# The key norms' row made by a store to DRAM and a broadcast read, in place of a diagonal matrix and TensorE

## The diff under test

The row goes through DRAM. After rounding query step 6, ScalarE issues a store of `key_rstd` to a DRAM tensor in key order; after rounding step 11 it waits for that store and issues a read of the 1,024 values into all partitions. The diagonal matrix, its product and the copies are gone, and the readers wait for the read. The matmul of the first direct scores no longer waits for the row.

```diff
-SPREAD_AT = (8, 10)
-DIAG_AT = 6
+STATS_OUT_AT, STATS_IN_AT = 6, 11
+    key_stats = nc.dram_tensor("key_stats", [1, NKT, P], F32, kind="Internal").ap()
-    key_rstd = at("key_rstd", 3.1875, [P, NKT])
+    key_stat = at("key_stat", 3.1875, [P, 1, NKT])
+    key_rstd = key_stat[:, 0, :]
-    diag = at("rstd_diag", 162, [P, NKT, P])
-            def take_rstd_row(half):
-                act.wait_ge(rstd_ps, half + 1)
-                nc.scalar.activation(rstd_row[:, half * BANK:(half + 1) * BANK], bank(psB, 3), ACT.Copy).then_inc(rstd_row_ready, 1)
+            def store_key_stats():
+                act.wait_ge(key_rstd_ready, 2)
+                act.dma_start(key_stats.rearrange("s m p -> p s m"), key_stat[:], allow_slow_non_contiguous=True).then_inc(key_stats_stored, 16)
+
+            def load_key_rows():
+                act.wait_ge(key_stats_stored, 16)
+                act.dma_start(rstd_row[:], key_stats[0].rearrange("m p -> (m p)").unsqueeze(0).broadcast_to((P, S))).then_inc(rstd_row_loaded, 16)
...
-                if e in (SPREAD_AT[0] + 2, SPREAD_AT[1] + 2):
-                    take_rstd_row(e // (SPREAD_AT[1] + 2))
+                if e == STATS_OUT_AT:
+                    store_key_stats()
+                if e == STATS_IN_AT:
+                    load_key_rows()
...
             def take_direct(m):
                 dve.wait_ge(d_ps, m + 1)
                 if m == 0:
-                    dve.wait_ge(rstd_row_ready, 2)
+                    dve.wait_ge(rstd_row_loaded, 16)
...
-            def make_diag():
-                dve.wait_ge(key_rstd_ready, 2)
-                dve.wait_ge(ident_loaded, 16)
-                for m in range(NKT):
-                    last = nc.vector.tensor_scalar(diag[:, m, :], ident[:], key_rstd[:, m:m + 1], None, ALU.mult)
-                last.then_inc(diag_ready, 1)
...
-                if e == DIAG_AT:
-                    make_diag()
...
                 if m == 0:
-                    pe.wait_ge(rstd_row_ready, 2)
+                    pe.wait_ge(key_ssq_ready, 1)
...
-            def spread_rstd(half):
-
-                if half == 0:
-                    pe.wait_ge(diag_ready, 1)
-                else:
-                    pe.wait_ge(rstd_row_ready, 1)
-                nc.tensor.matmul(bank(psB, 3), ones[:], diag[:, 4 * half:4 * half + 4, :].rearrange("p m t -> p (m t)"), start=True, stop=True).then_inc(rstd_ps, 1)
...
-                if e in SPREAD_AT:
-                    spread_rstd(SPREAD_AT.index(e))
```

More of the change, by code:

```diff
@@ L278, in build_program @@
     sq_ready, sq_added, key_ssq_ps = sem("sq_ready"), sem("sq_added"), sem("key_ssq_ps")
-    key_ssq_ready, key_rstd_ready, diag_ready, rstd_ps, rstd_row_ready = sem("key_ssq_ready"), sem("key_rstd_ready"), sem("diag_ready"), sem("rstd_ps"), sem("rstd_row_ready")
+    key_ssq_ready, key_rstd_ready, key_stats_stored, rstd_row_loaded = sem("key_ssq_ready"), sem("key_rstd_ready"), sem("key_stats_stored"), sem("rstd_row_loaded")
     q_by_act, q_by_dve, qT_ps, qT_by_act, qT_by_dve = sem("q_by_act"), sem("q_by_dve"), sem("qT_ps"), sem("qT_by_act"), sem("qT_by_dve")
@@ L1346, in scale_h @@
                 if k == RAW_K:
-                    pool.wait_ge(rstd_row_ready, 2)
+                    pool.wait_ge(rstd_row_loaded, 16)
                 pool.wait_ge(xs_loaded[xs_slot(k)], 16 * xs_use(k))
@@ L1374, in _ @@
             pool.wait_ge(key_ssq_ready, 1)
-            rsqrt_mean(key_rstd[:], key_ssq[:], D, key_rstd_ready)
+            rsqrt_mean(key_rstd, key_ssq[:], D, key_rstd_ready)
             for u in range(UNITS - 1):
```

## What the kernel has to compute

```python
mod = silu(c) @ ada_w + ada_b
shift, scale, gate = split(mod, 3)
h = rmsnorm(x, norm_g) * (1.0 + scale) + shift        # rmsnorm: x * rsqrt(mean(x*x) + EPS) * g
q, k, v, gate_v = split(h @ w_in)                     # 8 heads, 2 maps each, dk 128, dv 256
s = q @ k.T - slope * dist                            # causal
p = softmax(s)
o = (p[map 0] - lam * p[map 1]) @ v
o = rmsnorm(o, subln_g) * (1 - lam_init) * silu(gate_v)
x = x + gate * (o @ w_out)
return rmsnorm(x, final_g)
```

## The kernel as it stood

| | before |
|---|---|
| time, median of 3 | 681.75 us |
| profiled execution | 679.93 us |
| its slowest core, span | 678.1 us |
| spans of the 8 cores | 671.2 to 678.1 us |
| TensorE busy | 643.6 us (95%) |
| VectorE busy | 548.6 us (81%) |
| ScalarE busy | 397.8 us (59%) |
| GpSimd busy | 79.8 us (12%) |
| granted clock, mean | 0.992 of 2.4 GHz |
| DMA traffic | 165.62 MB, mean 244 GB/s |
| load of query weights, 512 KB: issue to landing, median of 32 | 6.4 us |
| load of `vector_cols`, 32 KB, at the start: issue to landing | 1.9 us |
| first reader of `rstd_row` (L1018) starts at | 236.0 us |

### Profiler output for the unedited kernel

One profiled execution on the slowest core, in us unless ns is written; L12 is line 12 of the kernel. 1 busy time (PEld: TensorE's weight loads), 2 busy tenths in 40 slices (PEclk: granted clock), 3 DMA queues, 4 the chain that ended last, 5 costly groups with the idle time before them and its releaser, 6 DMA issues.

```text
span 678.1 us, 8990 instructions; the slowest of 8 cores (671.2 to 678.1 us)
## 1 busy us (share of the span) xinstructions
PE 643.6 (95%) x3344; PEld 544.1 (80%) x3344; DVE 548.6 (81%) x651; ACT 397.8 (59%) x585; POOL 79.8 (12%) x68
## 2 busy tenths in 40 slices
PE   5999999999999999899999998999999999999994
PEld 2888788888877667788899887888999999997882
DVE  3889898999997786588868999875568887787985
ACT  3444446344556544657644442368997788777862
POOL 1422224910010000000001410000000000022000
PEclk9999999999999999999999989999999999999997
DMA  7999999999869663667465542447949999937992
GB/s 232 335 340 325 337 287 303 319 336 308 280 197 286 195 175 111 225 192 214 133 208 176 172 171 76 173 156 233 336 175 284 332 330 353 322 150 281 298 337 76
DMA packets 41229, 165.62 MB, mean 244 GB/s; under 512 B 4961, under 2 KB 5089, under 8 KB 30561
## 3 DMA queue, kind: packets, MB, share of 16 engines
q1 hardware_dynamic: 41042, 164.79, 75.1%
q10 hardware_dynamic: 144, 0.26, 0.1%
HBM read 163.98 MB, written 1.05 MB: 243 GB/s over the span
## 4 chain that ended last, share of the span: by engine, by line
PE 51%; DVE 25%; DMA 12%; ACT 5%; issue 5%; SPq 1%; POOL 0%; DVEq 0%; POOLq 0%; ACTq 0%
PE psA L1563 15%; DMA ada<-ada_T 8%; PE psA L1498 8%; PE psB L1631 7%; PE psA L1417 5%; PE psA L1435 4%; PE psB L1417 4%; DVE ada L1129 4%; PE psB L1526 3%; DVE wg_lo L963 2%; DMA wg_raw<-w_g 2%; DVE hT_lo L979 2%; DMA wv_raw<-w_vo 2%; DVE scores L1069 2%; PE psB L1480 2%
## 5 line engine op out<-in xcount | busy, mean ns | idle before, releaser
L711 ACT ACTIVATE wg_hi<-wg_raw 128x512 fp32r<-128x512 f32 x64 | 39.7, 627 | 77.6 <-PE psB L1526 57.9
L1129 DVE SCALAR_TENSOR_TENSOR ada<-ada,c_row 128x2048 f32<-128x2048 f32 x32 | 73.1, 2286 | 10.9 <-ACT c_row L782 7.1
L1563 PE MATMUL psA<-attn_T_lo,x_cols_hi 128*128 128x512 f32 x192 | 66.3, 345 | 0.0
L1563 PE MATMUL psA<-attn_T_hi,x_cols_lo 128*128 128x512 f32 x192 | 66.2, 345 | 0.0
L1563 PE MATMUL psA<-attn_T_hi,x_cols_hi 128*128 128x512 f32 x192 | 65.6, 342 | 0.3 <-DVE attn_T_lo L963 0.3
L1498 PE MATMUL psA<-hT_hi,q_tilde_hi 128*128 128x384 f32 (+5 forms) x192 | 58.2, 357 | 7.6 <-DVE scores L1069 6.8
L963 DVE TENSOR_TENSOR wg_lo<-wg_raw,wg_hi 128x512 fp32r<-128x512 f32 x64 | 51.2, 803 | 16.0 <-ACT wg_hi L711 15.4
L652 ACT ACTIVATE wkd_hi<-wkd_raw 128x512 fp32r<-128x512 f32 x32 | 20.2, 632 | 73.4 <-PE psB L1417 44.8
L1498 PE MATMUL psA<-hT_lo,q_tilde_hi 128*128 128x384 f32 (+5 forms) x192 | 55.9, 345 | 0.0
L1498 PE MATMUL psA<-hT_hi,q_tilde_lo 128*128 128x384 f32 (+5 forms) x192 | 55.4, 343 | 0.0
L1417 PE MATMUL psA<-hT_hi,wkd_hi 128*128 128x512 f32 x128 | 41.0, 402 | 7.9 <-DVE hT_lo L979 7.9
(11 more groups left out here) (190 smaller groups left out, 1679.9 us busy)
## 6 DMA issues: line engine op xcount, KB each, us to landing
ada<-ada_T SPq DMA_DIRECT2D x32, 1024.0 KB, 15.1
wv_raw<-w_vo SPq DMA_DIRECT2D x32, 1024.0 KB, 8.4
wq_raw<-w_q SPq DMA_DIRECT2D x32, 512.0 KB, 6.4
wg_raw<-w_g SPq DMA_DIRECT2D x64, 256.0 KB, 3.6
ada_gate<-ada_T SPq DMA_DIRECT2D x16, 1024.0 KB, 8.0
xT<-x_T SPq DMA_DIRECT2D x16, 512.0 KB, 15.2
wkd_raw<-w_kd SPq DMA_DIRECT2D x32, 256.0 KB, 13.0
wk<-w_k SPq DMA_DIRECT2D x16, 512.0 KB, 6.2
```

What stands on the lines that cost most here:

```text
L711: nc.scalar.activation(wg[e % WG_SPLITS][0][:], wg_raw[e % WG_SLOTS][:], ACT.Copy).then_inc(wg_hi_ready, 1)
L1129: nc.vector.scalar_tensor_tensor(out=ada[n % 4][:], in0=ada[n % 4][:], scalar=1.0, in1=c_row[:], op0=ALU.mult, op1=ALU.mult, accum_out=mod ...
L1563: last = nc.tensor.matmul(psA[:, to + P * jb0:to + P * (4 * half + 4)], xc[d % 2][a][:, kt, :], aT[b][:, attn_row(4 * half, kt), jb0 % 4:4 ...
```

## On the chip

New time over old: 1.0306, so slower.

The changed kernel takes 703.69 us (median of 6 runs, 701.55 to 706.07), the kernel before 682.29 us beside it (6 runs). The ratio is 1.0306, 95% interval 1.0276 to 1.0336: slower by about 21 us. In some executions the cores of one die have a lower granted clock and a longer time; comparisons leave these out, which leaves one run of four with the store alone and one of two with the store in the quiet stretch, and on the chip of the last two experiments most cores of both kernels had a granted clock of 0.95, so their times stand only beside the kernel before of the same series.

What follows compares the result with a forecast made beforehand. TensorE, with small bubbles left by VectorE, was taken to set the time; 1.73 us certain, about 1 for a bubble and up to 1 more gave 2.7 to 3.7, taken as 3: 678.8 us, 8 in 10 between 677.3 and 682.0.

Steps and rivals of the forecast that it cites:

- What the removed work is worth: Query steps: dropping VectorE's small operations, TensorE's two spreads and its late steps wins 2.7 to 3.7 us, taken as 3.
- The store's price: Store of 1,024 elements of 4 bytes to DRAM, beside busy DMA engines: expected to land in 5 to 9 us.
- The rival named in the prediction: Small elements take turns with weights' 4 KB packets, landing after some 15 us; TensorE loses 5, wins 3: 684 us; slower: 0.11.
- Delayed weight loads can be caught up: Between 224 and 228 us the DMA share is 0.19, so later landing and delayed weight loads can be caught up.
- ScalarE's wait at step 11: ScalarE waits 0 to 2 us for the store before issuing the load, nearly covered by its four-step lead.
- The row's deadline: The row is first needed where the direct scores are scaled, at about 236 us.
- That nothing later changes the balance: After the query steps nothing depends on absolute times, so the gain of about 3 us should reach the end.

Runs made afterwards that it cites:

- the store in the quiet stretch: Kernel before plus the 1,024-element store, issued behind the last query step where DMA engines are idle; only the kernel's end waits: 684.24 us (one run) against 680.9.
- the last two experiments: Kernel before plus the store spread to 512 bytes between elements: quiet, landing after 3.1 to 4.1 us; at query step 6 beside the weights, ratio 1.000.

## Afterwards

### Why the prediction was wrong

The main cause: the store of the norms writes 1,024 elements of 4 bytes that lie side by side in DRAM. It lands after 27.5 to 30.9 us where 5 to 9 were forecast, and for some 10 us of that hardly anything else moves (0 to 70 GB/s from 208 to 216 us over the eight cores, where it had been 221 to 395). With this store alone added to the kernel before, and nobody waiting for it, the kernel took 694.5 us (one run) against 680.9. With the same store spread to one element per 512 bytes, the time was that of the kernel before (ratio 1.000, 0.9977 to 1.0023). With the same 4 KB written in 128 runs of 32 bytes, the whole change was faster than before (ratio 0.9969); that variant brings the row back in another order of keys and so computes wrong scores, which makes it a measurement and no kernel to keep.

Point by point:

- **What the removed work is worth: forecast 2.7 to 3.7 us; roughly right.** With the store in 128 runs the change won 2.1 us (1.0 to 3.2 by the interval). VectorE's 1.57 us and TensorE's two spreads of 0.86 and 0.87 us lay on the chain. On the fastest cores of that variant the head scores, the first products behind the query steps, started at 262.2 us, where the median before was 265.8, but the median moved only to 265.0; on the slowest core part of it was given back, as ScalarE waited 1.24, 1.01 and 2.24 us for late weight loads.
- **The store's price: forecast 5 to 9 us; this is the step that failed.** It was read from transfers of 4 KB packets (6.4 us for 512 KB) and of 256-byte rows (1.9 us for 32 KB), and neither writes small elements to DRAM. The store took 10.9 and 14.7 us on idle DMA engines and about twice that beside the weights. Even spread out, the 1,024 elements landed after 8.9 to 16.9 us beside the weights (median 14.8), over the forecast; only with 128 runs did the store land as fast as forecast (3.9 to 6.2 us).
- **The rival named in the prediction, a landing after 15 us by taking turns with the weights' packets and 684 us, had the right side with the wrong mechanism and size.** In it only the small transfer was held up. Here the small one held up the large ones: weight loads issued within 5 us of it landed after 18.7 to 26.3 us on the slowest core, where the median before was 8.9.
- **"Delayed weight loads can be caught up": wrong for this store.** The ring of nine buffers covers some 12 us (nine steps of 1.36 us). The loads were held twice as long, and as each load waits for the fourth one before it, no new one was issued for 15 us. With no wait for the store in ScalarE's program it still stood 7.11 and 6.09 us for weights.
- **ScalarE's wait at step 11: forecast 0 to 2 us, measured 24.11 us on the slowest core.** It looks like the whole loss in the chain of waits, but it overlaps with the missing weights: adding the wait to the store alone moved the first head score from 278.8 to 281.6 us, and the store alone had moved it from 265.8 to 278.8.
- **The row's deadline** (first use at about 236 us) would have been missed too: the read back of the row was issued at 235.5 us and landed 10.2 us later. The first use began at 258.7 us, when the query steps had themselves slipped, and didn't wait.
- **That nothing later changes the balance: right.** On the slowest core the first head score started 22 us later than on the same core before, and its span grew by 23.4 us, from 676.3 to 699.7 us.

A smaller term was in no sum. TensorE stood still from 216 us, the granted clock fell from 1.00 to 0.50 (the 1.2 GHz level) between 220 and 224 us, and it was 0.50 when TensorE began again. The timeline of the changed kernel's slowest core:

```profile
238.34 1.22 PE L1432 MATMUL psA<-wq_hi,hq_hi 128*128 128x512 f32 x2 [22.19 <-DVE wq_lo L969]
239.36 1.05 PE L1432 MATMUL psA<-wq_lo,hq_hi 128*128 128x512 f32 x2
240.22 1.05 PE L1432 MATMUL psA<-wq_hi,hq_lo 128*128 128x512 f32 x2
241.07 1.01 PE L1432 MATMUL psA<-wq_hi,hq_hi 128*128 128x512 f32 x2
241.92 0.63 PE L1432 MATMUL psA<-wq_lo,hq_hi 128*128 128x512 f32 x2
242.39 0.62 PE L1432 MATMUL psA<-wq_hi,hq_lo 128*128 128x512 f32 x2
```

Four pairs took 3.58 us, and the next ones come every 0.46 us: 3.58 less 4 x 0.46 is 1.7 us lost to the clock.

The packets of the whole kernel rise from 41,229 to 42,413, by 1,184, which is 1,024 elements, 128 rows of the read and 32 more. The Trainium skill, "DMA: Bandwidth & Descriptors", Rules for kernel authors, says that a non-contiguous last dimension lowers to one descriptor per element; the trace agrees.

Elements of 4 bytes in 512-byte stretches of their own landed after 3.1 to 4.1 us with no other traffic, and runs of 32 bytes after 3.9 to 6.2 us beside the weights, so smallness by itself was cheap here. The price came where 1,024 small writes fell next to each other. The Trainium skill, "DMA: Bandwidth & Descriptors", Specifications, says that transfers under 512 B are done as read-modify-write. A read and a rewrite of a shared stretch, one behind the other, would look like what was measured, but the runs don't show what happens inside.

### What to carry to other kernels

Before a transposing store of a few kilobytes to DRAM, count the elements that are written next to each other, not the bytes, and price it by its landing in a trace. A transfer that nobody waits for can still stop a kernel: look at the landing times of the other transfers issued beside it, and at a hole in the GB/s. When the longest wait on the chain names one transfer, ask what the waiting engine would have stood for next; here adding the wait to the store alone cost some 3 us, where the store by itself had cost 13. No run here tried a form that keeps the order of the keys and is written quickly.

### What the runs showed of the hardware

- 1,024 writes of 4 bytes to one 4 KB stretch of DRAM landed after 10.9 and 14.7 us with no other traffic; the same writes 512 bytes apart landed after 3.1 to 4.1 us. The DMA engines were busy for less than 2 us of the 14.7 (share 0.23 in one window of 2 us, then 0.00). Loads issued 13 us behind the side-by-side store still landed after 12.5 us at the median, against 6.6, on a core where it had already landed.
- While such a store is under way, other transfers of the core, issued by another engine, nearly stand too: 0 to 70 GB/s from 208 to 216 us over the eight cores of the changed kernel, 221 to 395 before. Loads of 512 KB issued within 5 us of it landed after 18.7 to 26.3 us on the slowest core. From some 220 us on they moved again, before the store had landed.
- 128 writes of 32 bytes, which also lie side by side, landed after 6.2 us on a core whose DMA engines were 0.88 to 0.93 busy, and after 3.9 to 5.7 us on the others. How the price grows between 128 runs and 1,024 elements, and how it falls between 4 and 512 bytes of distance, wasn't measured.
